# First-pass input tiles moved from SyncE's DMA queue to GpSimd's, between the weight groups

## What was changed

The ten first-pass x tiles are issued by GpSimd, on the queue of the weights, in a fixed order between the groups. The order of that queue is now ada0, the identity, x1, x2, ada1, x3, ada2, ada3, x0, q0, x4, x5, q1, x6, x7, kv, x8, x9, then the caches. Each tile has a semaphore of its own as before, under a new name. SyncE issues the bias, the taps, eye4 and the bias row only after the second 128-column query product. No arithmetic changes, and the second pass keeps its x tiles on SyncE.

```diff
@@ act_norm1_square
         if s == 0:
-            act.wait_ge(self.sig(f"x_landed{t}"), (s, t))
+            act.wait_ge(self.sig(f"x_first{t}"), (s, t))
             x = self.xs0[t]
@@ gpsimd_program
         self.load(0, "ada0")
         nc.gpsimd.dma_start(out=self.identb[:, :], in_=self.ident_d).then_inc(d.sem, d.count(0, 16))
+        self.first_x(1, 2)
         self.load(0, "ada1")
+        self.first_x(3)
         self.load(0, "ada2")
-        for i in range(4):
-            self.load_after(0, f"ada{i}")
+        self.load_after(0, "ada0")
+        self.first_x(0)
+        self.load_after(0, "ada1")
+        self.first_x(4, 5)
+        self.load_after(0, "ada2")
+        self.first_x(6, 7)
+        self.load_after(0, "ada3")
+        self.first_x(8, 9)
@@ new
+    def first_x(self, *tiles):
+
+        for t in tiles:
+            landed = self.sig(f"x_first{t}")
+            rows = self.xp[0:128, :] if t == 0 else self.token_rows(0, t - 1)
+            self.nc.gpsimd.dma_start(out=self.xs0[t], in_=rows).then_inc(landed.sem, landed.count((0, t), 16))
@@ sp_x_tiles
-        for t in [1, 2, 3, 0, 4, 5, 6, 7, 8, 9] if s == 0 else range(NT):
+        for t in [] if s == 0 else range(NT):
             rows = self.xp[1024 * s:1024 * s + 128, :] if t == 0 else self.token_rows(s, t - 1)
-            if s == 0:
-                self.fetch(self.xs0[t], rows, f"x_landed{t}", (s, t))
-                continue
             if t >= 3:
...
         if s == 0:
+            sp.wait_ge(self.sig("pe_proj"), ("q", 0, 1, 0))
             self.sp_prologue_rest()
```

## What the kernel has to compute

```python
mod = silu(c) @ w_ada + b_ada                    # shift1, scale1, gate1, shift2, scale2, gate2
h   = rmsnorm(x, norm1_g) * (1 + sc1) + sh1
proj = h @ w_in                                  # q 1024 | k 256 | v 256 | glu_in 2048 | gates 2048
att  = sliding_window_attention(q, k, v, rel_table, sink)
y_b, new_conv = conv_module(glu_in, ...)         # depthwise conv (taps), layernorm, swish, projection
x = x + gt1 * ((g_a * (att @ w_attn_out) + g_b * y_b) @ w_out)
h2 = rmsnorm(x, norm2_g) * (1 + sc2) + sh2
gate, up = split(h2 @ w_ffn_up)
x = x + gt2 * ((silu(gate) * up) @ w_ffn_down)
y = rmsnorm_final(x)
```

## The kernel as it stood

| what | us |
|---|---|
| median of 3 runs (lowest 1341.03, highest 1371.29) | 1341.69 |
| the profiled execution's own time | 1341.0 |
| its span, slowest core | 1339.5 |
| spans of the 8 cores | 1334.7 to 1339.5 |
| TensorE (PE) busy in the span | 1268.8 (95%) |
| VectorE (DVE) busy | 612.5 (46%) |
| ScalarE (ACT) busy | 534.3 (40%) |
| GpSimd (POOL) busy | 306.9 (23%) |

### Profiler output for the unedited kernel

One profiled execution on the slowest core, in us unless ns is written; L12 is line 12 of the kernel. 1 busy time (PEld: TensorE's weight loads), 2 busy tenths in 40 slices (PEclk: granted clock), 3 DMA queues, 4 the chain that ended last, 5 costly groups with the idle time before them and its releaser, 6 DMA issues.

```text
span 1339.5 us, 27395 instructions; the slowest of 8 cores (1334.7 to 1339.5 us)
## 1 busy us (share of the span) xinstructions
PE 1268.8 (95%) x9576; PEld 713.5 (53%) x9576; DVE 612.5 (46%) x1765; ACT 534.3 (40%) x1441; POOL 306.9 (23%) x355
## 2 busy tenths in 40 slices
PE   1699999999999999999999999999999999999997
PEld 1365554555654565565445655455555456666443
DVE  0356777477227322223373577766812732222125
ACT  1455777455116411113362377754611641111013
POOL 1103444310336100001221144441033610000121
PEclk9899999999999999999999999999999999999999
DMA  9917554488751534864527454557333263344223
GB/s 170 224 29 152 116 106 97 97 209 155 126 95 35 92 68 75 162 139 103 132 113 153 83 124 100 103 107 212 70 64 65 35 123 68 75 79 87 45 60 126
DMA packets 36549, 143.08 MB, mean 107 GB/s; under 512 B 7417, under 2 KB 9465, under 8 KB 26805
## 3 DMA queue, kind: packets, MB, share of 16 engines
q0 software_dynamic: 12576, 83.65, 35.8%
q1 hardware_dynamic: 23837, 57.67, 15.0%
HBM read 193.56 MB, written 11.40 MB: 153 GB/s over the span
## 4 chain that ended last, share of the span: by engine, by line
PE 78%; DMA 6%; DVE 5%; ACT 4%; issue 4%; POOL 2%; DVEq 0%; ACTq 0%; POOLq 0%
PE psum_all L810 24%; PE psum_all L757 16%; PE psum_all L828 11%; PE psum_all L649 7%; DMA wsl<-wg 6%; PE psum_all L510 6%; PE psum_all L668 4%; PE psum_all L779 2%; PE psum_all L593 2%; DVE hT L1259 2%; ACT arena L959 2%; PE psum_all L609 1%; DVE arena L1371 1%; PE psum_all L517 1%; PE psum_all L580 1%
## 5 line engine op out<-in xcount | busy, mean ns | idle before, releaser
L810 PE MATMUL psum_all<-hT,wsl 128*128 128x384 bf16 x2112 | 345.4, 326 | 2.8 <-ACT hT L878 1.2
L810 PEld LDWEIGHTS psum_all<-hT,wsl 128*128 128x128 bf16 x2112 | 205.8, 98 | 140.5 <-issue 5.7
L1607 DVE TENSOR_TENSOR arena<-psum_all,arena 128x384 bf16<-128x384 f32 x132 | 73.4, 558 | 256.7 <-PE psum_all L810 245.6
L828 PE MATMUL psum_all<-wsl,arena 128*128 128x512 bf16 x792 | 172.9, 379 | 0.0
L1114 ACT ACTIVATE arena<-psum_all 128x384 bf16<-128x384 f32 x132 | 64.4, 493 | 259.4 <-PE psum_all L810 256.1
L959 ACT ACTIVATE arena<-arena 128x193 f32<-128x193 f32 x288 | 127.6, 445 | 72.0 <-DVE arena L1371 72.0
L319 POOL DMA_DIRECT2D wsl<-wg x68 | 38.2, 563 | 484.7 <-PE psum_all L810 238.6
L757 PE MATMUL psum_all<-hT,wsl 128*128 128x384 bf16 x768 | 140.5, 326 | 4.7 <-ACT arena L1047 2.2
L1760 POOL TENSOR_TENSOR arena<-arena 128x768 bf16<-128x768 f32 (+3 forms) x88 | 109.9, 1256 | 147.9 <-DVE arena L1378 128.3
L649 PE MATMUL psum_all<-hT,wsl 128*128 128x416 bf16 (+2 forms) x768 | 142.7, 331 | 0.0
L757 PE MATMUL psum_all<-arena,wsl 128*128 128x384 bf16 x768 | 140.5, 325 | 0.0
(11 more groups left out here) (133 smaller groups left out, 1308.5 us busy)
## 6 DMA issues: line engine op xcount, KB each, us to landing
wsl<-wg POOLq DMA_DIRECT2D x67, 1024.0 KB, 10.8
arena<-xp SPq DMA_DIRECT2D x34, 512.0 KB, 10.6
wsl<-wd POOLq DMA_DIRECT2D x8, 1408.0 KB, 11.1
yp<-arena SPq DMA_DIRECT2D x16, 512.0 KB, 2.6
arena<-arena SPq DMA_DIRECT2D x64, 78.2 KB, 2.6
arena<-arena SPq DMA_DIRECT2D x64, 78.2 KB, 2.2
arena<-arena SPq DMA_DIRECT2D x64, 78.1 KB, 2.6
arena<-arena SPq DMA_DIRECT2D x64, 78.1 KB, 3.7
```

The costliest lines, as they stand in the source:

```text
L810: m = nc.tensor.matmul(ps[:, 0:384], lhsT=v[:, kc, c0:c0 + 128], rhs=self.hT[:, kc, n0:n1], start=(kc == 0), stop=(kc == 7))
L828: m = nc.tensor.matmul(bank[t][:, :], lhsT=self.actT[:, 11 * kh + kc, 128 * t:128 * t + 128], rhs=v[:, kc, :], start=(kh == 0 and kc == 0) ...
L1607: i = nc.vector.tensor_tensor(out=self.actT[:, 2 * gi + fc, n0:n1], in0=self.bank(key)[:, 0:384], in1=self.sgs[turn % 2], op=ALU.mult)
```

## A guess before measuring

DMA was taken to bound the opening, about 70 us. A gain of 2 to 3 us at the first key product, less some to the clock, summed to about 2 us off 1341.7: 1339.4 us, range 1336.0 to 1342.8.

## Timing with the edit

The kernel needs nearly the same time, 0.49% more.

The changed kernel took 1349.3 us (median of 6 runs), the kernel before 1342.01 us (median of 6). The ratio is 1.0049 with a 95% interval of 1.0037 to 1.0062: 0.5% slower, beyond the measurement's uncertainty and outside the predicted range. Some executions of both kernels fell into a slower state of the chip; the medians count them, the ratio leaves them out.

The account below looks back on a forecast made before the run.

Parts of the forecast that it names:

- That the opening is bound by DMA and the same bytes must come, so only their order pays: Opening: DMA engines run full from about 3 to 69 us while TensorE waits for weights; only the bytes' order can pay.
- That one queue keeps the engines full: Opening: GpSimd's queue alone should keep engines fed, as from 99 us on at 149 to 200 GB/s.
- The strongest way to the other side: Opening: one strict queue underfills engines, each group 1 us later, kv at 67 to 68, end about 1345 us; no chance given.
- ada3, the last scale and shift group, at 34 us and q1, the second query group, at 51 us: Opening weight landings: ada3 at 34 us instead of 39.84, q1 17 us later at 51 instead of 57.
- kv at 61 to 62 us, a gain of 2 to 3 us: First key product, 64.64 us before, waits for kv: two tiles and a group more, 4 + 5.7, gives 61 to 62.
- takes some: Before the first key product: the bias, issued in between, takes some of kv's gain; not sized.
- The comparison with the kernel before: First key product: its start at 64.64 us before was set against kv at 61 to 62, gaining 2 to 3 us.
- The clock: Query products: a new idle gap may lose some gain to the clock; both took 7.04 us, one after a 3.40 gap.
- That a shift in the opening reaches the end nearly whole, and no more: After the first 70 us: TensorE is busy almost without gap, so an early shift reaches the end nearly whole, no more.

## Afterwards

### Why the prediction was wrong

The prediction was 1339.4 us with 1336.0 to 1342.8; the kernel took 1349.3, 0.5% slower than before instead of 0.2% faster. The main cause: kv, the weight group that the first key product waits for, landed 3.8 us later (66.9 instead of 63.1 us, mean of the eight cores), because the attention bias and the convolution's taps, 0.92 MB, were served ahead of it. Before, they stood on SyncE's queue behind all ten tiles and landed at 70.9 and 71.8 us; with the tiles gone from that queue nothing held them back, and they landed at 59.0 and 63.5. The first key product started 3.5 us later and, behind the longer wait, ran 2.0 us longer.

Two runs take kv's delay away, from either side. With the bias and the taps issued behind kv, kv landed at 63.5, its product started at 63.93 (63.83 before), and the kernel took 1344.04 us, ratio 1.0019 (1.0010 to 1.0029); what is left there is a slower product (4.39 us instead of 3.56) and 0.8 us at the end of the program. With kv put ahead of tiles 6 and 7 instead, and everything else left as in the change, kv landed at 62.7 and the kernel took 1342.57 us, ratio 1.0003 (0.9992 to 1.0014): no loss that these times can resolve was left.

- **That the opening is bound by DMA and the same bytes must come, so only their order pays.** Right. The engines fell idle near 70 us before and after, and the place of 0.9 to 1 MB gave and took nearly all of kv's delay.
- **That one queue keeps the engines full.** Right. The DMA share was 0.94 to 1.08 in the windows of the change from 60 to 69 us, and with all tiles on the one queue, only reordered, no loss was resolved. (The three full slices that the prediction took "from 99 us on" begin at 101.75 us.) The strongest way to the other side was named as one queue that does not fill the engines; its kv time of 67 to 68 us came true on core 7 (67.5), but by luck and not by its mechanism.
- **ada3, the last scale and shift group, at 34 us and q1, the second query group, at 51 us.** Mis-sized. The fourth modulation product came at 37.05 on average and the second query product at 54.60. The first group, reckoned from "about 5 us" plus 5.7, was there at 12.8 and not 10.7, and three groups and three tiles then took 24.2 us, reckoned 23.1. The gain at q1 was 1.1 us and not 6. From ada3 to q1 the reckoning of 17 us held (17.5 between the two products).
- **kv at 61 to 62 us, a gain of 2 to 3 us.** This step decided. The sum gives 60.7; the key product started at 67.35. Of the miss, 3.6 us were already there at q1. From the second query product to the key product 12.75 us passed, where a group and two tiles were priced at 9.7; the other 3.0 us are the bias and taps, of which the prediction only said that the bias "takes some". With both issued behind kv the key product started at 63.93 instead of 67.35. Without this term the change would have gained nothing at kv, for q1 came so late; with it, it lost.
- **The comparison with the kernel before.** This is the error of reasoning behind it. The new order was set against one time of the old, the key product's start at 64.64, and not against what the old order had served by then. There, on core 7, tile 6 had landed at 59.2 and kv landed at 63.0, with only a remainder of tile 7 (63.9), tiles 8 and 9, the bias and the taps still to come, so there was little left to gain by putting tiles behind kv. The bias and the taps went from behind it to ahead of it. At the hardware queue's own price on the page before (57.67 MB in 15.0% of 1339.5 us, 3.5 us for 1 MB) their 0.92 MB are an estimated 3.2 us; putting them back moved kv by 3.4 us.
- **The bias's wait.** Harmless alone: with only the wait added to the kernel before it took 1342.57 us, ratio 1.0003. With only the tiles moved and the bias issued at once, 1346.43 us, ratio 1.0035 (1.0021 to 1.0049), and kv's product at 67.17: the bytes pass ahead of kv in either place.
- **The clock.** Named as a possible loss out of the gain, not sized. On core 7 TensorE stood idle 5.29 us before the key product, and the granted clock was 0.58 and then 0.50 from 66 to 72 us, 1.2 of 2.4 GHz; the product took 6.29 us instead of 3.61. Filling the wait with products that nobody reads brought the mean from 5.59 back to 3.56 us at the same start. The Trainium skill, page "TensorE: Matmul & The Clock Gate", section "HAM oscillation — how this bites in real kernels", describes this pattern, a product that starts at the low clock after a wait for DMA; the trace agrees, with those numbers.
- **That a shift in the opening reaches the end nearly whole, and no more.** The first half is right: 5.4 us are there when the convolution begins, mean of eight cores, and 6.3 at the start of the last matmul. "No more" is wrong: the spans differ by 7.2. From the slowest core before to the slowest after, the shift is 6.3 us at the start of the convolution (109.3 to 115.6), 7.4 at the last matmul's start (1329.8 to 1337.2) and 8.2 in the span. The last 0.8 us lie behind the last matmul: 9.7 us from its start to the end before and with only SyncE's wait added, 10.5 us in every kernel that had the tiles on GpSimd's queue. Why the end takes longer, and where the 0.9 us between the convolution's start and the last matmul come from, was not isolated.

### What to carry to other kernels

Before work is put into "order of need", read when each transfer lands now, and list what already comes behind the one that matters: every byte that the new order moves from behind it to ahead of it delays it, unless as many go the other way. Ask also what each moved transfer was holding back. A transfer on an almost empty second queue does not wait behind the first queue's backlog, so issuing it late does not keep it out of the way; gate it on the use of the load that it must not disturb. And a new wait on TensorE is to be priced with the slower product behind it, here 3.5 us of later start plus 2.0 us.

### What the runs showed of the hardware

- **Two queues did not share the engines by age.** The bias, 772 KB, issued on SyncE's idle queue at 49.4 us, landed in 11.0 us, while kv, issued ten microseconds before it on GpSimd's backlogged queue, took 28.2. Behind a backlog of tiles in its own queue the same bias took 53.6 us; issued after the opening, in the run with the bias behind kv, 4.1 us (all core 7). The Trainium skill says in "DMA: Bandwidth & Descriptors", section "Queues, rings and completion order", that a DMA engine goes round robin between the queues it has work for; the landings agree.
- **The place of the same bytes did not matter to the last one.** With the bias first or late, the key product that needs kv started at 67.17 and 67.35 us, though ada1's product on core 7 moved by 2.8 us.
- **The clock fell for a wait of 5.29 us and around shorter ones too.** In the kernel before, core 7 waited 2.37 us ahead of the second query product; the granted clock was 0.50 from 58 to 60 us, and that product took 7.04 us for 32 matmuls. On cores where it ran at the full clock throughout it took 5.36. The wait's length alone does not decide: in the run with only SyncE's wait added, core 6 waited 2.52 us there and took 5.36.
